# Experts worked in order of size, with 192, 192, 160, 160 and four times 128 slots

## What was changed

The router sorts the experts by size (`by_size`, the eight largest of the sizes less a sixteenth of the expert's number, so that no two are equal), makes a table of which expert has which rank (`of_rank`), and puts `place` and later the gates in order of rank by a product with it and a sum. `order` holds the expert's number at each rank. The condition for the sparse branch is now that each size is at most its rank's cap. `first_expert_tiles` is gone: all weights are loaded in the stage `moe`, by an expert's number that SP reads into a register. The gates are finished at the start of the stage `moe`, and `find_homes` runs ahead of the first split.

An expert's body takes its cap: up matmuls of 2 x cap and cap columns; the second piece of rows, and in the down part the four matmuls of it, only for caps over 128. The first four experts (`LONG`) are written out, the next three are a loop, the last is written out. `y_rows` has the caps' sum of rows, without the last expert's.

```diff
+CAPS = (192, 192, 160, 160, 128, 128, 128, 128)
+LONG = sum(c > P for c in CAPS)
...
+    def loads_by_rank(self, sp, order):
+        for n in range(self.parts * N_TILES):
+            e, j = divmod(n, N_TILES)
+            if j == 0:
+                expert = sp.value_load(order[0:1, e:e + 1], min_val=0, max_val=EXPERTS - 1)
+            if n >= RAW:
+                sp.wait_ge(self.lo_done, n - RAW + 1)
+            self.load(sp, expert, j)
...
+def by_size(eng):
+    for e in range(LONG):
+        yield e, CAPS[e], CAPS[e + 1]
+    with eng.Fori(LONG, EXPERTS - 1) as e:
+        yield e, P, P
+    yield EXPERTS - 1, P, None
...
-                    out = ps[:, 2 * which + m % 2, 0:2 * SLOTS]
+                    out = ps[:, 2 * which + m % 2, 0:2 * cap]
                     for k in range(KD):
                         mm = nc.tensor.matmul(out, wh[:, k, cs], both[:, k, :], start=(k == 0), stop=False)
...
-                        mm = nc.tensor.matmul(out[:, 0:SLOTS], wl[:, k, cs], xg[0][:, k, :], start=False,
+                        mm = nc.tensor.matmul(out[:, 0:cap], wl[:, k, cs], xg(cap, 0)[:, k, :], start=False,
                                               stop=(k == KD - 1))
...
-                    for i in range(4):
+                    for i in range(4 if cap > P else 2):
...
         keep_busy(prog, 6, 5)
-        turn(0, at_start=True)
-        keep_busy(prog, 6, 4)
-        with pe.Fori(0, LAST) as e:
-            expert(e, False)
-        expert(LAST, True)
+        turn(0, CAPS[0], at_start=True)
+        keep_busy(prog, 6, 6)
+        for ranked in by_size(pe):
+            expert(*ranked)
...
         S_.split_hi(act, 0, 0)
+        x_hi(0, CAPS[0])
         S_.split_hi(act, 0, 1)
-        x_hi(0)
...
+        low_gate, top_gate = find_homes()
         S_.split_lo(dve, 0, 0)
+        x_lo(0, CAPS[0])
         S_.split_lo(dve, 0, 1)
-        x_lo(0)
-        low_gate, top_gate = find_homes()
...
+                link(nc.vector.tensor_tensor(count[:, :], count[:, :], tie, ALU.subtract))
+                link(nc.vector.max(by_size[:, :], count[:, :]))
+                link(nc.vector.tensor_tensor(of_rank, count[:, :].unsqueeze(1).to_broadcast(square),
+                                             by_size[:, :].unsqueeze(2).to_broadcast(square), ALU.is_equal))
...
+                link(in_rank_order(nc, link, rank_place, place[:, :, :], of_rank, spread_out))
...
+                nc.vector.max_index(order, by_size[:, :], count[:, :])
+                link(nc.vector.tensor_tensor(fits[:, :], by_size[:, :], caps, ALU.is_lt))
+                nc.vector.tensor_reduce(flag[:, :], fits[:, :], AX_X, ALU.min)
```

More of the change, by code:

```diff
@@ L2721 @@
 SLOT_PAD = 256
-TABLE_COLS = SLOTS + 2 * NT + EXPERTS
+CAPS = (192, 192, 160, 160, 128, 128, 128, 128)
+LONG = sum(c > P for c in CAPS)
+FIRST_ROW = [sum(CAPS[:e]) for e in range(EXPERTS)]
+TABLE_COLS = SLOTS + 2 * NT + 3 * EXPERTS
+assert len(CAPS) == EXPERTS and all(c > P for c in CAPS[:LONG]) and all(c == P for c in CAPS[LONG:]) and max(CAPS) == SLOTS
 assert N_TILES % RAW == 0 and N_TILES % SPLITS == 0
@@ L3203, in sparse_parts @@
     homes = prog.x_free.rearrange("p k n -> p (k n)").rearrange("p (t n) -> p t n", n=D)
[L3204 to L3208, removed]
+    place, gates = by_rank
+    iota, token_id, first_row = table[:, 0:SLOTS], table[:, SLOTS:SLOTS + 2 * NT], table[:, SLOTS + 2 * NT:SLOTS + 2 * NT + EXPERTS]
     S_ = PartStream(prog, st, EXPERTS, w1, w3, w2, hi, lo)
@@ L3251, in wide, with ended, spots @@
         return x.rearrange("p (b n) -> p b n", n=BANK)
-    def ended(part):
-        return ps[:, 4 + 2 * part:6 + 2 * part, :].rearrange("p b (k n) -> p (b k) n", n=P)
+    def ended():
+        return ps[:, 4:6, :].rearrange("p b (k n) -> p (b k) n", n=P)
     def tensor(pe):
-        def spots(n):
+        def spots(n, cap):
             pe.wait_ge(pick_ready, n)
-            for b in range(2):
-                rows = slice(0, P) if b == 0 else late
+            for b in range(2 if cap > P else 1):
+                rows = slice(0, P) if b == 0 else slice(0, cap - P)
                 for t in range(NT):
@@ L3278, in turn @@
+            late = cap - P
+            for k in range(KD if late else 0):
+                mm = nc.tensor.transpose(ps[:, 2, k * late:(k + 1) * late], rows_in[0:late, 1, k * P:(k + 1) * P],
+                                         prog.ident[0:late, 0:late])
             mm.then_inc(turned, 1)
         def turn_pick():
-            pe.wait_ge(y_late, LAST + 1)
+            pe.wait_ge(y_late, LONG + 1)
             for t in range(NT):
[L3284 to L3287, removed]
+                m = nc.tensor.transpose(ps[:, 6, t * P:(t + 1) * P], pick[:, t, 0:P].bitcast(F32), prog.ident)
@@ L3481, in add_last, with expert @@
                                                op0=ALU.mult, op1=ALU.add)
-        def expert(e, last):
+        def expert(e, cap, following):
             S_.split_lo(dve, e, 2)
-            if not last:
+            if following:
                 make_pick(e + 1)
@@ L3544, in fetch_rows, with expert @@
             fetch(rows_in[:, 0, :], prog.x_rows, spot[:, 0:1], rows_landed)
-            fetch(rows_in[late, 1, :], prog.x_rows, spot[late, 1:2], rows_landed)
-        def expert(e, last):
+            if cap > P:
+                late = slice(0, cap - P)
+                fetch(rows_in[late, 1, :], prog.x_rows, spot[late, 1:2], rows_landed)
+        def expert(e, cap, following):
             for c in range(NC):
@@ L3582, in gpsimd, with loads @@
         ins.then_inc(acc_ready, 1)
-        with pool.Fori(0, LAST) as e:
-            expert(e, False)
-        pool.wait_ge(home_ready, 2)
-        for t in range(NT):
-            fetch(homes[:, t, :], y_all[0:LAST * SLOTS], home[:, 0, t:t + 1], first_landed)
-        expert(LAST, True)
-    return S_.loads, tensor, scalar, vector, gpsimd
+        for ranked in by_size(pool):
+            if ranked[2] is None:
+                pool.wait_ge(home_ready, 2)
+                for t in range(NT):
+                    fetch(homes[:, t, :], prog.y_rows, home[:, 0, t:t + 1], first_landed)
+            expert(*ranked)
+    def loads(sp):
+        S_.loads_by_rank(sp, order)
+    return loads, tensor, scalar, vector, gpsimd
 def dense_buffers(prog, own, name):
@@ L3614, in dense_ffn, with moe_experts @@
             st.gpsimd(gpsimd)
-def moe_experts(prog, name, w, gates, place, chosen, flag, table, gather):
+def moe_experts(prog, name, w, to_finish, gates, by_rank, flag, order, table, gather):
     nc = prog.nc
@@ L3680, in router @@
         top = prog.sbuf("moe_top", [P, NT, 8], own)
+        place = prog.sbuf("moe_place", [P, NT, EXPERTS], own)
+        count, by_size, fits = (prog.sbuf(f"moe_{n}", [P, EXPERTS], own) for n in ("count", "by_size", "size_fits"))
+        of_rank, spread_out = ranking
+        first_tie = SLOTS + 2 * NT + EXPERTS
+        tie, caps = (table[:, first_tie + i * EXPERTS:first_tie + (i + 1) * EXPERTS] for i in range(2))
         neg = prog.sbuf("moe_neg", [P, NT], own)
-        den = prog.sbuf("moe_den", [P, NT], own)
-        e = prog.sbuf("moe_e", [P, NT, EXPERTS], own)
         acc, x_tok = prog.acc, prog.x_tok
```

331 lines of the change are left out of this document (168 added, 163 removed).

## The program it belongs to

```python
logits = (xt @ w_router).astype(jnp.float32) + b_router.astype(jnp.float32)
top_v, top_i = lax.top_k(logits, TOP_K)                       # TOP_K = 2 of 8 experts
gates = jax.nn.softmax(top_v, axis=-1)
dense_gate = jnp.sum(jax.nn.one_hot(top_i, N_EXPERTS, dtype=jnp.float32) * gates[..., None], axis=1)
for e in range(N_EXPERTS):
    y = y + dense_gate[:, e:e + 1].astype(x.dtype) * swiglu(xt, w1[e], w3[e], w2[e])
```

## The kernel as it stood

| | |
|---|---|
| median of the runs | 2504.33 us (2502.93 to 2504.35) |
| span of the profiled execution | 2502.0 us; its own time outside the span isn't listed |
| PE / PEld busy | 2430.6 us (97%) / 2002.6 us (80%) |
| DVE / ACT / POOL busy | 1732.9 us (69%) / 1067.2 us (43%) / 608.8 us (24%) |
| DMA | 348.79 MB, mean 139 GB/s |
| costliest groups | L2829 split low 315.6 us, L3322 405.4 us, L3325 353.9 us, L2824 split high 254.8 us |

### One profiled run, no edit

The page is one execution under the profiler, slowest core; times in us unless marked ns, Lnnn a source line. Parts: engine busy times, 40 slices in busy tenths (PEclk is TensorE's granted clock), DMA queues, the critical chain, the costliest instruction groups (busy, mean ns, idle before and its releaser), DMA issues. The chain is left out here.

```text
span 2502.0 us, 39731 instructions
## 1 busy us (share of the span) xinstructions
PE 2430.6 (97%) x15149; PEld 2002.6 (80%) x15149; DVE 1732.9 (69%) x2869; ACT 1067.2 (43%) x1626; POOL 608.8 (24%) x497
## 2 busy tenths in 40 slices
PE   8999999999999999999999999999999999999998
PEld 6788887888887899799999999978676677766576
DVE  7945666577986768666766667674986656687567
ACT  4444543411222353454555555543344544244453
POOL 2405313330330420334423344330032000024001
PEclk9999999999999999999999999999999999999999
DMA  4321012356552774677777777753221213222021
GB/s 160 88 82 52 2 33 75 108 174 202 167 196 92 204 256 154 198 238 234 246 224 252 237 231 247 255 176 122 72 80 45 86 48 112 85 80 79 28 85 68
DMA packets 265192, 348.79 MB, mean 139 GB/s; under 512 B 23184, under 2 KB 221008, under 8 KB 264400
## 3 DMA queue, kind: packets, MB, share of 16 engines
q1 hardware_dynamic: 250272, 301.24, 37.4%
q0 software_dynamic: 9136, 30.28, 3.6%
q10 hardware_dynamic: 5632, 15.21, 1.8%
HBM read 323.37 MB, written 20.71 MB: 138 GB/s over the span
## 5 line engine op out<-in xcount | busy, mean ns | idle before, releaser
L2829 DVE TENSOR_TENSOR moe_w_lo<-ring,moe_w_hi 128x2048 fp32r<-128x2048 f32 x144 | 315.6, 2192 | 132.2 <-ACT moe_w_hi L2824 132.1
L3322 PE MATMUL ps<-x_feat_r,moe_w_hi 128*128 128x384 f32 x1408 | 405.4, 361 | 0.0
L3325 PE MATMUL ps<-x_feat_r,moe_w_lo 128*128 128x192 f32 x1408 | 353.9, 251 | 0.0
L2824 ACT ACTIVATE moe_w_hi<-ring 128x2048 fp32r<-128x2048 f32 x144 | 254.8, 1770 | 96.7 <-PE ps L268 71.2
L3325 PEld LDWEIGHTS ps<-x_feat_r,moe_w_lo 128*128 128x128 f32 x1408 | 269.9, 192 | 0.4
L3322 PEld LDWEIGHTS ps<-x_feat_r,moe_w_hi 128*128 128x128 f32 x1408 | 264.5, 188 | 0.6 <-issue 0.2
L272 PE MATMUL ps<-x_free_r,ring_r 128*128 128x512 f32 x496 | 195.9, 395 | 0.0
L271 PE MATMUL ps<-ring_r,x_feat_r 128*128 128x256 f32 (+2 forms) x576 | 184.1, 320 | 0.0
L268 PE MATMUL ps<-x_feat_r,ffn_w_hi 128*128 128x512 f32 x352 | 139.4, 396 | 1.2 <-DVE ffn_w_lo L2772 1.2
L272 PE MATMUL ps<-x_feat_r,ffn_w_lo 128*128 128x512 f32 x352 | 139.5, 396 | 0.0
L271 PE MATMUL ps<-x_free_r,ffn_w_hi 128*128 128x512 f32 x352 | 138.6, 394 | 0.0
(11 more groups left out here) (686 smaller groups left out, 6343.0 us busy)
## 6 DMA issues: line engine op xcount, KB each, us to landing
ring<-in_moe_w SPq DMA_DIRECT2D x120, 1024.0 KB, 5.5
ring<-in_w_in SPq DMA_DIRECT2D x32, 1024.0 KB, 5.3
ring<-in_ffn_w SPq DMA_DIRECT2D x30, 1024.0 KB, 6.6
ring<-in_gdn_w_in SPq DMA_DIRECT2D x12, 1024.0 KB, 5.6
ring<-in_ada_t SPq DMA_DIRECT2D x24, 512.0 KB, 4.1
cond_w<-in_ada_t POOLq DMA_DIRECT2D x24, 512.0 KB, 6.4
ring<-in_moe_w SPq DMA_DIRECT2D x24, 512.0 KB, 3.8
ring<-in_s_w_glu SPq DMA_DIRECT2D x8, 1024.0 KB, 8.5
```

The lines of the kernel that those rows point to most:

```text
L2824: self.prog.nc.scalar.activation(self.flat(self.hi, j % SPLITS, j), self.raw(j), ACT.Copy).then_inc(self.hi_done, 1)
L2829: self.prog.nc.vector.tensor_tensor(self.flat(self.lo, j % SPLITS, j), self.raw(j), self.flat(self.hi, j % SPLITS, j).bitcast(F32), ALU.su ...
L3322: mm = nc.tensor.matmul(out, wh[:, k, cs], both[:, k, :], start=(k == 0), stop=False)
L3325: mm = nc.tensor.matmul(out[:, 0:SLOTS], wl[:, k, cs], xg[0][:, k, :], start=False, stop=(k == KD - 1))
```

## Timing with the edit

Change in run time: -2.3%.

2446.24 us, median of 4 runs (2439.36 to 2450.35), against 2504.32 (2502.93 to 2504.35) before: ratio 0.977 (95% interval 0.975 to 0.979), 58 us faster where 80 were forecast. The profiled execution is the longest of the four (2450.35 us, span 2448.7).

What follows compares the result with a forecast made beforehand. TensorE, 97% busy, was taken as the bound: -93.2 us of its work, -2.0 tail, +7.2 boundaries, +4 last expert, +3.6 start make -80.4, from 2504.3 to 2424 us; range 2400 to 2450.

Steps and rivals of the forecast that it cites:

- The pair with a floor: Up matmul pairs: a 128-column matmul costs at least 0.109 us, so 0.257 a pair at 160 slots, 0.232 at 128.
- Rival 1: Up pairs go by columns without a floor, 0.238 and 0.191 us a pair; 2398 us in all; chance 0.11.
- Two experts at 160: Up matmuls of the two 160-slot experts: 5.1 us less each, 10.2 together.
- Three experts at 128: 128-slot experts before the last: 58.4 us of TensorE each, plus 2.4 of late weights at three boundaries, 7.2.
- My schedule: Weight tiles from a 128-slot expert's first down tile: down tiles in time, next expert's first three late 1.5, 0.4, 0.5 us.
- The last expert: Last 128-slot expert: its loads share the queues with two 2 MB gathers, charged 4 us (0 to 8).
- The half clock: TensorE at 1.2 instead of 2.4 GHz behind three boundary waits: up to 9 us more, in the range only.
- The start: First up pair: 2.9 us later through expert 0's later load, 0.7 for the router's longer chain, 3.6 in all.
- The tail: End of the stage: fewer copies, subtracts and placing matmuls, 11 us become 8, 1 given back, net 2.0 off.
- Rival 2: Three raw weight slots bind throughout if loads take 8 us: 69 us a 128-slot expert, 2457 in all; chance 0.16.
- Rival 3: Sorted sizes miss a cap and all experts run densely on 512 tokens: about +830, 3330 us; chance 0.02.
- The price of a us per late fetch of code: Written-out expert bodies: no cost expected; one late instruction fetch at each new body would be a us each, 4.

Runs made afterwards that it cites:

- wide_low: The changed kernel with the second matmul of each up pair of the 128-slot experts widened from 128 to 192 columns: 2444.0 us.
- raw3_split4: The changed kernel, loop written out, still three raw slots, but a fourth split buffer and each split one tile earlier: 2434.0 us.
- raw4: The changed kernel, loop written out, with four raw slots instead of three, split buffers and order as they were: 2427.4 us.
- raw4_split4: The changed kernel, loop written out, with four raw slots, a fourth split buffer and each split one tile earlier: 2414.9 us.
- caps_192x7: The changed kernel with seven experts at 192 slots and only the last at 128, sorted order kept: 2495.1 us.
- early: The changed kernel with the largest expert's first three tiles loaded at the end of the stage before: 2445.5 us.
- early1: raw4_split4 with only the first tile loaded in the stage before and four filler pairs at the start instead of six: 2411.1 us.
- best: early1 with VectorE's compares for the next expert's slots moved behind the first chunk's sums: 2409.6 us.

## Looking back

### Why the prediction was right, and where 22 us went

- Direction, mechanism and range held, the range with 4 us to spare: one of the four runs (2450.35) lies above it. Every miss but the tail's is on the slow side, so nothing was right by errors that cancel. **The pair with a floor** was forecast at 0.257 and 0.232 and measured at 0.258 and 0.233; wide_low shows that it is a floor. 0.233 less the 0.119 of the earlier trace rows is 0.114 us for the second matmul. By the Trainium skill (TensorE: Matmul & The Clock Gate, section LDWEIGHTS) a weight load takes its columns over 1.2 GHz, by estimate 107 ns for 128; this case's trace agrees within 7 ns. Rival 1 is out. The 81 ns at 128 columns of the Trainium skill (TensorE: Matmul & The Clock Gate, section Back-to-back issue gap) does not hold for this form of matmul. Rival 1's 0.238 and 0.191 scale the pair's own 0.286; by the 0.2305 of the earlier trace rows columns alone would have been 0.216 and 0.173, further off still.
- **Two experts at 160**: two stretches 9.8 us shorter, forecast 10.2. In them are 0.9 us that the forecast counts at the 128-slot experts: the second of the two turns the first 128-slot expert's rows. Against that, TensorE's waits rose by 0.5 us in each.
- **Three experts at 128**: 191.9 us, forecast 3 x 60.8 = 182.4. Busy time was near the forecast (59.0 and 57.8 at full clock, against 58.4). The term that was too small is the sum of waits: 15.4 us (4.96 + 4.94 + 5.48) where 7.2 stood; 0.03 of 64.6, 1.9 us, is clock. My schedule began at the first down tile and so left out what is just ahead of it: the two half-size up tiles of the last chunk last 1.85 us each, and the split of the first down tile begins only with the first of them; it needs more than they give, and 1.5 us were late at each expert. The boundary cost 2.1 where I had 1.5. raw3_split4 removes the one, raw4 most of the other.
- The Trainium skill (Perfetto Trace Analysis, section Identifying Performance Opportunities) says that the same gap repeating can mean too few buffers. Here it did: 1.5 us at the first down tile of every 128-slot expert and 2.1 at each boundary, and one slot more with one buffer and an earlier split took nearly all of both away in the first three. In the earlier trace rows nothing of it was to be seen: 0.4 us of waits an expert. The slack was used up only when TensorE got faster.
- **The last expert**: 67.05 us, forecast 61.1 (the stretch before from 1586.08 to 1664.56, 78.5, less 19.6, 0.94 and 0.8, plus 4); 6.84 of waits where 4 stood, and 3.4 of clock (0.05 of 67).
- **The half clock** behind short waits was priced at up to 9 us, but put in the range and not in the sum. It took 1.9 and 3.4 in these experts and 2.6 in the first one, whose first up tiles ran at 0.50 after a wait of 3.77 us: 7.9 in this execution. The price was for three boundaries; only one low window stood at a boundary, the others behind the first down tile, inside the last expert and at the start. Some of it belonged in the sum.
- **The start**: first pair 6.1 us later, of which the stage before was 1.7 late by itself, ahead of the change; 4.4 where 3.6 stood (the router's chain 1.8 for 0.7, what follows 2.6 for 2.9). The start varies, though: with the same code there the first pair of wide_low stood at 1035.17, not 1039.70. **The tail**: 2.8 us shorter, forecast 2.0.
- These misses are 9.5 + 5.95 + 2.6 + 0.8 + 1.7 + 0.4 less 0.8, some 20 us; with 6.8 in the unchanged remainder, which the forecast put at nothing, they make the 27 between 80.4 and the 53.3 of this execution.
- Rival 2 came near in time (2457) but not in kind: loads took 5.7 us in the median, not 8, and raw4_split4 runs the same loads at 322 GB/s with 0.14 us of idle in a stretch. Rival 3 did not occur: 384-column matmuls stand in two experts only. The price of a us per late fetch of code stood on no row; caps_192x7, with all bodies written out, shows none of it.
- early corrects my account of the start: the first load is late, but three loads just ahead of the gather are no remedy, since the rows are needed as much as the tile.

### What to carry to other kernels

When a matmul stream is shortened, redo the schedule of everything that feeds it over the whole period, its short tiles included, not from the place where the change is; the slack that the old speed left over shows in no view. Count splitting and reloading of a buffer as one chain: in the experts concerned a slot more gave 20.9 us, an earlier split 7.5, both together 27.5. And keep room for the clock in the sum: three of the nine waits of 1.5 us and more in these experts cost 1.7 us again in the window that followed. Before a gain at the start is put down to an edit, it has to be larger than what the start moves by itself: 4.5 us here.

### What was not expected of the hardware

- 256 + 192 columns (0.228 us a pair) are no slower than 256 + 128 (0.233); narrowing the second matmul from 192 to 128 columns bought nothing by itself.
- The granted clock also fell in code that the change does not touch: 1.00 before, 0.82 to 0.84 in four stretches after. Two of them come back in nearly every profile of the new order. What sets them off was not tried and stays open.
- Three 1 MB loads issued just ahead of a gather of rows (768 KB at most) held it up by some 2.6 and 3.5 us: it landed 7.3 and 8.2 us after its issue, against 4.6 to 5.0 in the nine profiles without such loads. One load issued as far ahead held it up by 1 us at most (5.8 in early1, 4.8 in best).
